# Reading the moving operand and writing the output in reverse column order in every three-pass projection

**Trace summary.** One profiled execution on the slowest core, in us unless ns is written; L12 is line 12 of the kernel. 1 busy time (PEld: TensorE's weight loads), 2 busy tenths in 40 slices (PEclk: granted clock), 3 DMA queues, 4 the chain that ended last, 5 costly groups with the idle time before them and its releaser, 6 DMA issues.

```text
span 2007.2 us, 33468 instructions
## 1 busy us (share of the span) xinstructions
PE 1910.4 (95%) x13373; PEld 1700.7 (85%) x13373; DVE 1240.9 (62%) x1853; ACT 920.2 (46%) x1441; POOL 228.9 (11%) x179
## 2 busy tenths in 40 slices
PE   5999989999999899999989998999999999989998
PEld 3776757778888589998889998998899999879997
DVE  5455365543564646677576767666875557787564
ACT  5344353322332522177464654357554444655353
POOL 2000104430452000032000000000000010000001
PEclk9999989999999999999999999999999999999999
DMA  9611465433223433222445553532345453225553
GB/s 389 235 63 64 168 231 189 162 118 108 105 72 106 168 129 112 97 85 84 168 164 175 190 178 126 187 127 85 132 174 178 169 182 133 95 95 177 187 182 126
DMA packets 43951, 296.79 MB, mean 148 GB/s; under 512 B 4976, under 2 KB 6128, under 8 KB 11696
## 3 DMA queue, kind: packets, MB, share of 16 engines
q1 hardware_dynamic: 36576, 247.48, 35.6%
q10 hardware_dynamic: 6048, 42.50, 5.9%
q0 software_dynamic: 1200, 5.02, 0.7%
HBM read 293.94 MB, written 1.05 MB: 147 GB/s over the span
## 4 chain that ended last, share of the span: by engine, by line
PE 82%; DVE 10%; ACT 4%; DMA 2%; issue 2%; POOL 1%; DVEq 0%; ACTq 0%; SPq 0%; POOLq 0%
PE acc L462 23%; PE acc L463 22%; PE acc L464 22%; DVE w_lo L397 2%; PE acc L457 2%; PE acc L459 2%; PE acc L458 2%; PE wk L555 2%; PE wk L1733 1%; ACT w_hi L387 1%; PE acc L1722 1%; DMA ada_ring<-in_w_ada 1%; PE wk L1462 1%; PE acc L1483 1%; PE wk L1470 1%
## 5 line engine op out<-in xcount | busy, mean ns | idle before, releaser
L397 DVE TENSOR_TENSOR w_lo<-w_raw,w_hi 128x1024 fp32r<-128x1024 f32 (+2 forms) x472 | 575.4, 1258 | 181.1 <-ACT w_hi L387 179.6
L462 PE MATMUL acc<-Hhi,w_hi 128*128 128x272 f32 (+2 forms) x2048 | 654.6, 320 | 22.8 <-DVE Hlo L826 7.6
L387 ACT ACTIVATE w_hi<-w_raw 128x1024 fp32r<-128x1024 f32 (+2 forms) x472 | 452.3, 1005 | 429.9 <-PE acc L464 332.9
L463 PE MATMUL acc<-Hlo,w_hi 128*128 128x272 f32 (+2 forms) x2048 | 637.7, 311 | 0.0
L464 PE MATMUL acc<-Hhi,w_lo 128*128 128x272 f32 (+2 forms) x2048 | 636.2, 311 | 0.0
L462 PEld LDWEIGHTS acc<-Hhi,w_hi 128*128 128x128 f32 x2048 | 388.9, 190 | 69.2 <-issue 39.5
L464 PEld LDWEIGHTS acc<-Hhi,w_lo 128*128 128x128 f32 x2048 | 388.0, 189 | 19.7
L463 PEld LDWEIGHTS acc<-Hlo,w_hi 128*128 128x128 f32 x2048 | 388.8, 190 | 18.1
L462 PE MATMUL acc<-Fhi,w_hi 128*128 128x256 f32 (+2 forms) x864 | 263.5, 305 | 3.3 <-DVE w_lo L397 1.8
L463 PE MATMUL acc<-Flo,w_hi 128*128 128x256 f32 (+2 forms) x864 | 263.4, 305 | 0.0
L464 PE MATMUL acc<-Fhi,w_lo 128*128 128x256 f32 (+2 forms) x864 | 262.8, 304 | 0.0
(11 more groups left out here) (415 smaller groups left out, 2662.3 us busy)
## 6 DMA issues: line engine op xcount, KB each, us to landing
w_raw<-in_w_ffn_in SPq DMA_DIRECT2D x44, 1024.0 KB, 4.8
ada_ring<-in_w_ada ACTq DMA_DIRECT2D x40, 1024.0 KB, 5.9
w_raw<-in_w_mlp_in SPq DMA_DIRECT2D x32, 1024.0 KB, 4.9
w_raw<-in_w_mlp_out SPq DMA_DIRECT2D x32, 1024.0 KB, 4.8
w_raw<-in_w_ffn_out SPq DMA_DIRECT2D x32, 704.0 KB, 4.1
ada_first<-in_w_ada SPq DMA_DIRECT2D x8, 1024.0 KB, 20.2
w_raw<-in_w_ret_v SPq DMA_DIRECT2D x8, 1024.0 KB, 4.8
w_raw<-in_w_ret_g SPq DMA_DIRECT2D x8, 1024.0 KB, 4.7
```

The lines of the kernel that those rows point to most:

```text
L387: act.activation(w_hi[:, r, a:b], w_raw[:, r, a:b], ACT.Copy).then_inc(hi_done, 1)
L397: dve.tensor_tensor(w_lo[:, r, a:b], w_raw[:, r, a:b], w_hi[:, r, a:b].bitcast(F32), ALU.subtract).then_inc(lo_done, 1)
L462: pe.matmul(o, w_hi[:, r, w], x_hi(k), start=k == 0, stop=False)
L463: pe.matmul(o, w_hi[:, r, w], x_lo(k), start=False, stop=False)
```

**Starting point.**

| | before |
|---|---|
| time, median of 3 runs (lowest to highest) | 2007.46 us (2004.85 to 2011.32) |
| profiled execution: span | 2007.2 us |
| TensorE matmuls: busy | 1910.4 us (95%), 13373 instructions |
| TensorE weight loads: busy (overlap the matmuls) | 1700.7 us (85%) |
| VectorE: busy | 1240.9 us (62%) |
| ScalarE: busy | 920.2 us (46%) |
| GpSimd: busy | 228.9 us (11%) |
| mean DMA rate | 148 GB/s |
| mean granted TensorE clock | 0.988 of full speed |

**Reference program.**

```python
def conv_ffn(h, w_in, conv_w, conv_b, w_out):
    a = dwconv3(h @ w_in, conv_w, conv_b)
    gate, up = jnp.split(a, 2, axis=-1)
    return (jax.nn.silu(gate) * up) @ w_out

    ...
        x = x + g1 * rmsnorm(y_lat, norm_g[i, 1])
        h = modulate(rmsnorm(x, norm_g[i, 2]), sh2, sc2)
        x = x + g2 * rmsnorm(conv_ffn(h, ffn_w_in[i], ffn_conv_w[i], ffn_conv_b[i], ffn_w_out[i]), norm_g[i, 3])
```

**Patch.** Each of the six matmuls in `project` gets its moving operand with the columns in descending address order, and the PSUM output tile also in descending order. Column j of the moving operand still lands in column j of the output, so every later reader finds the same tile. Stationary operands, the number and order of instructions, the waits and all buffers stay as they are. Matmuls outside `project` are not changed.

```diff
@@ -443,7 +443,7 @@
                 for j, (c, k) in enumerate(order):
-                    o = acc_tile(p, r, c)
+                    o = acc_tile(p, r, c)[:, ::-1]
                     if p.solo and k == 0 and c % (p.tiles // 2) == 0:
                         solo_bank(pe, p, st.s, c // (p.tiles // 2))
@@ -454,14 +454,14 @@
                     if p.kind == "tok":
                         w = slice(k * 256, k * 256 + 256)
                         toks = slice(P * c, P * c + P)
-                        pe.matmul(o, x_hi(k)[:, toks], w_hi[:, r, w], start=k == 0, stop=False)
-                        pe.matmul(o, x_hi(k)[:, toks], w_lo[:, r, w], start=False, stop=False)
-                        mm = pe.matmul(o, x_lo(k)[:, toks], w_hi[:, r, w], start=False, stop=k == last)
+                        pe.matmul(o, x_hi(k)[:, toks], w_hi[:, r, w][:, ::-1], start=k == 0, stop=False)
+                        pe.matmul(o, x_hi(k)[:, toks], w_lo[:, r, w][:, ::-1], start=False, stop=False)
+                        mm = pe.matmul(o, x_lo(k)[:, toks], w_hi[:, r, w][:, ::-1], start=False, stop=k == last)
                     else:
                         w = slice((k * p.C + c) * P, (k * p.C + c + 1) * P)
-                        pe.matmul(o, w_hi[:, r, w], x_hi(k), start=k == 0, stop=False)
-                        pe.matmul(o, w_hi[:, r, w], x_lo(k), start=False, stop=False)
-                        mm = pe.matmul(o, w_lo[:, r, w], x_hi(k), start=False, stop=k == last)
+                        pe.matmul(o, w_hi[:, r, w], x_hi(k)[:, ::-1], start=k == 0, stop=False)
+                        pe.matmul(o, w_hi[:, r, w], x_lo(k)[:, ::-1], start=False, stop=False)
+                        mm = pe.matmul(o, w_lo[:, r, w], x_hi(k)[:, ::-1], start=False, stop=k == last)
```

**Outcome.** The kernel now needs 1.0% more time.

| | before | after |
|---|---|---|
| time, median (lowest to highest) | 2007.39 us (2004.85 to 2011.32, 4 runs) | 2028.85 us (2026.64 to 2030.68, 4 runs) |
| ratio | | 1.0102, 95% interval 1.0088 to 1.0116 |
| profiled execution: span | 2007.2 us | 2024.9 us |
| TensorE matmuls: busy | 1910.4 us | 1931.2 us |
| VectorE, ScalarE: busy | 1240.9, 920.2 us | 1239.8, 920.3 us |

A forecast was written before the change was run, and what follows sets the result against it. The prediction took TensorE to be the bound, by the changed matmuls, with some 94% of their 1,465 us streaming columns. It summed 2007.5 us + 0 for streaming + 0 for waits to 2008 us, range 2001 to 2035 us.

The forecast's parts named there:

- What bounds the kernel: TensorE, by the changed matmuls in `project`: 73% of the chain of waits, about 1,465 us of the 2,007 us span.
- No change of rate, +0 us for streaming, likeliest time 2008 us: Changed matmuls: descending order touches the same words, so streaming stays one column per clock, +0 us; within 0.3% had chance 0.60.
- 9 ns as what a matmul costs besides its columns: Each changed matmul: 9 ns besides streaming its columns at 0.43 ns a column; only this or the streaming rate can show.
- The range, from a few clocks more for each matmul: About 11,300 matmuls: one clock more of start cost each is 5 us, five clocks 24 us; range 2001 to 2035 us.
- Two clocks for a column, about 3380 us: Changed matmuls: descending neighbours taken singly, not in pairs, about 1,375 us more; gets most of the 0.35 for slower.

**Why the prediction was half right.**

**What bounds the kernel: right.** The prediction said that the changed matmuls are about 73% of the chain that ended last and that only their distance from start to start can show. TensorE's matmuls were busy 21 us longer in a span 18 us longer, VectorE and ScalarE as long as before (1239.8 and 920.3 us against 1240.9 and 920.2).

**No change of rate, +0 us for streaming, likeliest time 2008 us: wrong.** The step that failed was the inference that a descending order, since it touches the same words and neighbours still follow one another, asks for no other rate. The main cause of the slowdown is the descending read of the moving operand from SBUF. With that read alone reversed the kernel took 2029.12 us; with the PSUM output alone reversed it took 2007.98 us, against 2007 us before and 2028.85 us with both. The distance from the start of one matmul to the start of the next went from 226.7 to 233.3 ns at 512 columns in the first feed-forward part, from 117.6 to 120.0 ns at 256 in the second, and from 113.4 to 118.0 ns at 256 with moving weights; at 272 columns the mean stayed at 125 ns. Summed over all back-to-back pairs of the two traces that is 12.0 us at 512 columns, 8.5 at 256, 3.1 with moving weights and -0.1 at 272: 23.5 us over 10,691 distances, 2.2 ns or 5.3 clocks of 2.4 GHz each. The remaining distances were 5.9 us shorter in this pair of traces, which leaves 17.6 us; with the output alone reversed they were 4.2 us shorter too, so this isn't the work of the descending read, and it was not followed further. The prediction also took 9 ns as what a matmul costs besides its columns, from the difference between 256 and 512 columns at 0.43 ns a column. At one column per clock of 2.4 GHz it was 11 ns at 256 and 13 ns at 512 before the change already, so a part that isn't the same for all sizes could be seen in the trace of the kernel before.

**The range, from a few clocks more for each matmul: right in size, partly by luck.** The prediction reckoned five clocks on some 11,300 matmuls, 24 us, as the upper part of its range; the measured mean is 5.3 clocks. But it called this a start cost, equal for all sizes, and named nothing that would cause it; that five clocks were chosen is luck. It isn't equal: in the mean over the back-to-back pairs it was 13 clocks at 512 columns (16 in the first feed-forward part, 544 to 560), 5 at 256 with stationary weights, 8 with moving weights and none at 272. The 60% chance for a difference within 0.3% was put on the wrong side, and most of the 35% for slower was given to the two clocks for a column that come next.

**Two clocks for a column, about 3380 us: didn't occur.** The prediction feared that ascending neighbours are read in pairs and descending ones singly. 233.3 ns for 512 columns is 560 clocks, far below 1,024. Descending neighbours still come at nearly one a clock.

**What in the descending read costs the time: shown in part.** The distance depends, among other things, on how the addresses of the two operands stand to each other. Moving the weights by 128 bytes and the activations by 512, in the old ascending order, took the 512-column distance from 226.7 to 231.7 ns and cost 10 us in the whole kernel. In the last MLP stage, where this relation changes by 128 bytes from one 128-deep product to the next, the descending pattern of distances moved by one product. What VectorE, ScalarE and GpSimd did meanwhile made no difference: where all three stood still the 512-column distance was 226.5 ns before and 233.3 ns after, where all three worked 226.6 and 233.3. So it is most likely that the streaming of a matmul and the weight load that overlaps it disturb each other in SBUF; that is inferred, as no run has a matmul without its weight load. The address doesn't settle the distance alone: with the same code and buffers the kernel before ran two slots of a 256-column stage at 113 ns and, after a pause of 0.54 us, all later ones at 118 ns. What chooses between the two stays open, and it makes the reading of a single stage at 256 columns uncertain by up to 4.5 ns. The main cause doesn't rest on such a reading: with the moving read alone reversed the kernel was as slow as with the whole change, and at 512 columns every stage had the same distance in the two. The Trainium skill's page "SBUF — State Buffer", section "Who interferes with whom", gives TensorE two independent read ports, one for the moving operand and one for the weight load. The runs don't agree with independence in time: a shift of the weights against the activations changed the 512-column distance by 5 ns.

**What stays open** is why descending is the worse order. At the same addresses it was the worse one in nearly every stage of 512 and 256 columns (233.3 against 226.7 and 236.7 against 231.7 ns at 512 columns, 118.0 against 113.4 and 120.0 against 117.6 ns with moving weights). In the two token projections of the first block it was the quicker one, with 118.6 and 118.5 ns against 119.3 and 119.4. But the simple picture, in which each read of the weight load holds up the stream by some amount, fell: with half the stationary columns the descending 512-column distance stayed at 233.3 ns, and the ascending one rose from 226.7 to 229.7. A stationary operand in descending order, which would tell whether it is the common direction that hurts, is in no run here, and no shift other than 128 bytes is.

**What to carry to other kernels.**

Where TensorE is the bound and weights are loaded for every matmul, measure the distance from start to start and compare it with columns over clock; what lies above (13 ns at 512 columns here, before the change) depends on the order in which the moving operand is read and on the address of the stationary operand relative to it, and 128 bytes were worth 5 ns a matmul at 512 columns. Keep the moving operand ascending unless a measurement of the whole kernel says otherwise; a reversed output can be had in PSUM for nothing that the time shows, if a reversal is wanted. Don't judge such a change by one stage: with the same shift of the weights one stage became 4.5 ns quicker and another 5 ns slower, and one stage of the untouched kernel went from 113 to 118 ns on its own.

**What the runs showed of the hardware that was not expected.**

- With descending writes to PSUM the kernel is as fast as with ascending ones (2007.98 against 2007 us).
- The descending read costs nothing at 272 columns (125 ns in both orders), but 6.6 ns at 512.
- In the descending order the distances are nearly without scatter and lie on the same 233.3 ns (560 clocks) for several tensors whose ascending distances differ (226.7 and 229 ns), and they stay there with half the stationary columns. With the weights moved by 128 bytes some slots lie on 236.7 ns (568 clocks) instead.
- A shift of the weight buffers by 128 bytes against the activations (leaving multiples of 512 aside), with nothing else changed in the work, made the ascending kernel 10 us slower.
- Back-to-back matmuls of 256 columns in ascending order ran at 113.3 ns (272 clocks) or at 117.8 ns (283 clocks) in one and the same stage of one execution of the kernel before. The distance held from slot to slot and changed after a pause of 0.54 us.
